# Pages of four sequences weighed and summed by strips during projection and prompt attention, the rest at the end of four turns; page numbers read untested

## The diff under test

1. `w_cmp` and the page table are loaded in `project_qkv` (g == 8). At g == 18, 22, 26 and 30 SP loads 4 pages each, one page of each of the sequences 0 to 3 (`load_strips`), in all pages 0 to 3, and POOL weighs them at the end of its part of the stage.
2. Each head of `prompt_attention` begins with 32 matmuls of 256 columns that sum pages 4h to 4h + 3 of sequences 0 to 3: sequence s has strip s, so nothing is folded, and four pages accumulate in the bank. They go to columns 192 to 447 of banks 6 and 7; DVE copies (h = 0) or adds them into `summed_early`. In heads 0 to 2 SP loads the next 16 pages at granules 4, 6, 8 and 10 of the head and POOL weighs one or two of them after each cut from the seventh granule on. In head 3 SP loads two quarters of selected pages there.
3. In `sample_attention` sequences 0 to 3 read `summed_early`. For sequences 4 to 7 turn t, for t = 0 to 3, sums pages 4t to 4t + 3 of all four sequences, at the turn's end between `pvw` and `fin`; DVE copies or adds them into `vsum`. Turns 4 to 7 sum nothing, and turn 4 is the first to wait for these sums. ACT's `take_sums` is gone, `fin` goes to bank 5, the window comes in one DMA instead of four. SP's order in a turn: page numbers, the fourth quarter after `pv0`, window, new rows and three quarters after `pvw`, then the next strips when the sums are made.
4. Page numbers are read without a test.
5. The eight window copies go to the recurrence, one per pair of heads, at gate load 6, with the wait for them at that stage's end.

The core of the diff:

```diff
@@ -483,15 +483,46 @@
+    qkv_at = w.at
+    qrows = w(DB, 2, P)
+    kT = w(2, 2, NT)
+    wcmp = w(2, HD)
+    table = w(NPG * DB)
+    wcmp_in, table_in = sem("ps_wcmp"), sem("ps_table")
+    EARLY = 4
+    strips = Carve(work, 14696)
+    early_rows = [xT[:, :, :].rearrange("p a t -> p (a t)")[:, 0:2048], xT[:, :, :].rearrange("p a t -> p (a t)")[:, 2048:4096],
+                  strips(2048), oflat[:, 0:2048]]
+    early_slot = [x.rearrange("p (j c) -> p j c", c=KVC) for x in early_rows]
+    early_pages = [sem(f"ep_landed{i}") for i in range(4)]
+    early_weighted = sem("ep_weighted")
+    cmp_pages = a["cache_kv_cmp"][0].rearrange("n t c g d -> n t (c g d)")
+
+    def page_numbers(first, n):
+        numbers = table[0:1, first:first + n].bitcast(I32)
+        return nc.values_load_multi_w_load_instructions(numbers, engines=[mybir.EngineType.SP], min_val=0, max_val=a["cache_kv_cmp"].shape[1] - 1,
+                                                         skip_runtime_bounds_check_because="a page table holds numbers of pages of its cache")[1]
+
+    def strip_numbers(first, turn):
+        return [page_numbers((first + s) * NPG + 4 * turn, 4) for s in range(4)]
+
+    def load_strips(sp, place, signal, numbers, i):
+        for s in range(4):
+            sp.dma_start(place[:, s:s + 1, :], cmp_pages[ds(numbers[s][i], 1), :, :].rearrange("n t c -> t n c")).then_inc(signal, 16)
+
+    def weigh(place, s):
+        x = place[:, s, :].rearrange("p (c g d) -> p c g d", c=2, d=HD)
+        return nc.gpsimd.tensor_tensor(x, x, wcmp.unsqueeze(2).to_broadcast([P, 2, NKV, HD]), ALU.mult)
...
     def project_qkv():
-        v = Carve(work, w.at)
+        v = Carve(work, qkv_at)
...
         held, turned = sem("qkv_held"), sem("qkv_turned")
@@ -527,13 +558,18 @@
-                    if g == 12:
-                        for b in range(DB):
-                            sp.dma_start(o["kv_win_sample"][0, b, 0:WIN - TS].rearrange("t c g d -> t (c g d)"),
-                                         a["cache_kv_win"][0, b, TS:WIN].rearrange("t c g d -> t (c g d)")).then_inc(win_stores, 16)
+                    if g == 8:
+                        for half in range(2):
+                            sp.dma_start(wcmp[64 * half:64 * half + 64], a["w_cmp"][0].rearrange("c l d -> l c d")).then_inc(wcmp_in, 16)
+                        sp.dma_start(table[0:1, :].bitcast(I32), a["page_table"].rearrange("b n -> (b n)").unsqueeze(0)).then_inc(table_in, 16)
+                    if g == 18:
+                        sp.wait_ge(table_in, 16)
+                        numbers = strip_numbers(0, 0)
+                        sp.wait_ge(low_out, 32)
+                    if g in (18, 22, 26, 30):
+                        load_strips(sp, early_slot[(g - 18) // 4], early_pages[(g - 18) // 4], numbers, (g - 18) // 4)
...
-                sp.wait_ge(win_stores, 16 * DB)
@@ -619,6 +655,13 @@
                 pool.wait_ge(low_out, 32)
+                pool.wait_ge(wcmp_in, 32)
+                for i in range(4):
+                    pool.wait_ge(early_pages[i], 64)
+                    for s in range(4):
+                        last = weigh(early_slot[i], s)
+                    last.then_inc(early_weighted, 1)
+                pool.wait_ge(early_weighted, 4)
@@ -794,31 +828,23 @@
-    xT_rows = xT[:, :, :].rearrange("p a t -> p (a t)")
...
     more = [page_rows(left(4 * KVC)) for _ in range(3)]
-    sel_slot = pages[0:4] + [pages[5], more[0], page_rows(qT_rows)]
-    slot = dict(w=pages[4], c0=page_rows(xT_rows[:, 0:2048]), c1=page_rows(xT_rows[:, 2048:4096]), c2=more[1], c3=more[2])
+    sel_slot = early_slot[0:2] + pages[2:4] + [pages[5], more[0], page_rows(qT_rows)]
+    slot = dict(w=pages[4], c0=pages[0], c1=pages[1], c2=more[1], c3=more[2])
...
+    summed_early = strips(KVC)
...
     def load_window(sp, b):
-        for j in range(4):
-            sp.dma_start(slot["w"][:, j:j + 1, :], a["cache_kv_win"][0, b:b + 1, j * P:(j + 1) * P].rearrange("b t c g d -> t b (c g d)")).then_inc(landed["w"], 16)
+        sp.dma_start(slot["w"], a["cache_kv_win"][0, b].rearrange("(j t) c g d -> t j (c g d)", t=P)).then_inc(landed["w"], 16)
@@ -835,6 +861,7 @@
+        WEIGHED = (0, 1, 3, 4, 6, 7, 9, 10, 12, 14, 16)
@@ -869,8 +891,17 @@
                         load_early(sp, n)
-                    if n == 3:
-                        first_pages()
+                    h, step = n // 16, n % 16 - 4
+                    if h < EARLY - 1:
+                        if step == 0:
+                            numbers = strip_numbers(0, h + 1)
+                        if step in (0, 2, 4, 6):
+                            load_strips(sp, early_slot[step // 2], early_pages[step // 2], numbers, step // 2)
+                    else:
+                        if step == 0:
+                            numbers = page_numbers(0, 8)
+                        if step in (0, 2):
+                            load_selected(sp, step // 2, numbers[2 * step:2 * step + 4])
                     if n >= 10 and n % 4 == 2:
@@ -885,6 +916,14 @@
                     nc.gpsimd.tensor_tensor(early_low[n % 4][:, :, :], early_raw[n % 4], early_high[n % 4][:, :, :].bitcast(F32), ALU.subtract).then_inc(early_cut, 1)
+                    h, step = n // 16, n % 16 - 6
+                    if h < EARLY - 1 and step >= 0:
+                        for k in range(WEIGHED[step], WEIGHED[step + 1]):
+                            if k % 4 == 0:
+                                pool.wait_ge(early_pages[k // 4], 64 * (h + 2))
+                            last = weigh(early_slot[k // 4], k % 4)
+                            if k % 4 == 3:
+                                last.then_inc(early_weighted, 1)
@@ -917,7 +956,15 @@
                     pe.wait_ge(DV.sem, DV.before(h))
+                    pe.wait_ge(early_weighted, 4 * h + 4)
                     settled(pe)
+                    for half in range(2):
+                        cols = slice(256 * half, 256 * half + 256)
+                        for i in range(4):
+                            pg = 4 * h + i
+                            for s in range(4):
+                                last = mm(bank[6 + half][32 * s:32 * s + 32, 192:448], const("blocksum")[:, 30 - 2 * pg:62 - 2 * pg], early_slot[i][:, s, cols], start=i == 0, stop=i == 3)
+                    PE.done("sums", last)
                     for u in U:
@@ -1090,6 +1139,9 @@
                     soft(1)
+                    dve.wait_ge(PE.sem, PE.at("sums", h))
+                    sums, made = summed_early.rearrange("p (a b) -> p a b", b=256), psum[:, 6:8, 192:448]
+                    DV.done("sums", tt(sums, sums, made, ALU.add) if h else nc.vector.tensor_copy(sums, made))
                     for u in U:
...
         LAST = DB - 1
+        LATE = DB - EARLY
+
+        def sums_of(b):
+            return (summed_early if b < EARLY else vsum), group(b % EARLY)
@@ -1161,61 +1218,49 @@
-                numbers, others = page_numbers(8, 8), page_numbers(0, 8)
-                load_summed(sp, 2, numbers[0:4])
-                load_selected(sp, 0, others[0:4])
-                load_summed(sp, 3, numbers[4:8])
-                load_selected(sp, 1, others[4:8])
-                others = page_numbers(8, 8)
+                numbers = page_numbers(8, 8)
                 for q in (2, 3):
-                    load_selected(sp, q, others[4 * q - 8:4 * q - 4])
+                    load_selected(sp, q, numbers[4 * q - 8:4 * q - 4])
                 load_window(sp, 0)
+                new_rows(0)
+                numbers = strip_numbers(EARLY, 0)
+                for n in Q:
+                    load_strips(sp, slot[f"c{n}"], landed[f"c{n}"], numbers, n)
                 numbers = page_numbers(NPG, 12)
...
                     load_selected(sp, i, numbers[4 * i - 16:4 * i - 12])
-                new_rows(0)
-                numbers = page_numbers(NPG, 16)
-                sp.wait_ge(summed, 1)
-                settled(sp)
-                for q in Q:
-                    load_summed(sp, q, numbers[4 * q:4 * q + 4])
                 for b in range(LAST):
-                    after = b + 2 < DB
-                    if after:
-                        numbers = page_numbers((b + 2) * NPG, 16)
                     fourth = page_numbers((b + 1) * NPG + 12, 4)
-                    if after:
-                        sp.wait_ge(summed, b + 2)
-                        settled(sp)
-                        load_summed(sp, 0, numbers[0:4])
+                    if b + 1 < LATE:
+                        numbers = strip_numbers(EARLY, b + 1)
                     sp.wait_ge(PE.sem, PE.at("pv0", b))
...
                     load_selected(sp, 4 * b + 7, fourth)
-                    if after:
-                        load_summed(sp, 1, numbers[4:8])
+                    if b + 2 < DB:
+                        others = page_numbers((b + 2) * NPG, 12)
                     sp.wait_ge(PE.sem, PE.at("pvw", b))
...
```

(59 more changed lines are left out.)

58 lines of the change are left out of this document (21 added, 37 removed).

## The computation

```python
def compress(kv_blocks, w_cmp):
    return jnp.einsum('bnlcgd,cld->bncgd', kv_blocks, w_cmp.astype(kv_blocks.dtype))

past_c = pool_cmp[layer, page_table].reshape(DB, nbp, BLOCK, 2, N_KV, HEAD_DIM)
summ = jnp.concatenate([compress(past_c, w_cmp), ...], axis=1)
```

## Baseline

| | us |
|---|---|
| median of 3 runs | 2649.28 |
| the runs, from and to | 2637.55, 2657.93 |
| the profiled execution | 2655.56 |
| its span in the trace | 2653.7 |
| prompt attention in it (252 to 474) | 222 |
| sample attention in it (474 to 774) | 300 |

### One profiled run, no edit

One profiled execution on the slowest core, in us unless ns is written; L12 is line 12 of the kernel. 1 busy time (PEld: TensorE's weight loads), 2 busy tenths in 40 slices (PEclk: granted clock), 3 DMA queues, 4 the chain that ended last, 5 costly groups with the idle time before them and its releaser, 6 DMA issues. The chain is left out here.

```text
span 2653.7 us, 58543 instructions
## 1 busy us (share of the span) xinstructions
PE 2377.8 (90%) x22976; PEld 2154.4 (81%) x22976; DVE 1310.8 (49%) x2433; ACT 974.1 (37%) x1888; POOL 414.0 (16%) x522
## 2 busy tenths in 40 slices
PE   6898999478759998889879899899998999999898
PEld 3897888244439986777769899899998999999898
DVE  3563333124325545665645443766665335666532
ACT  2332444234333343333424232444443223444332
POOL 0001333466610002223220000000000000000000
PEclk9998999789879998999999999999999999999999
DMA  4854333678855521222227452544544444544453
GB/s 151 289 145 130 93 88 91 225 245 292 292 164 164 149 74 47 68 62 71 66 87 247 123 178 65 159 151 142 154 146 126 151 150 128 157 145 144 129 161 102
DMA packets 370463, 381.74 MB, mean 144 GB/s; under 512 B 37690, under 2 KB 329613, under 8 KB 368985
## 3 DMA queue, kind: packets, MB, share of 16 engines
q1 hardware_dynamic: 363956, 358.80, 44.7%
q0 software_dynamic: 1872, 15.73, 1.6%
q10 hardware_dynamic: 4438, 4.40, 0.6%
HBM read 359.17 MB, written 27.94 MB: 146 GB/s over the span
## 5 line engine op out<-in xcount | busy, mean ns | idle before, releaser
L232 DVE TENSOR_TENSOR ffn_lo<-ffn_raw,ffn_hi 128x1024 fp32r<-128x1024 f32 x264 | 319.6, 1223 | 365.7 <-ACT ffn_hi L228 365.4
L228 ACT CAST ffn_hi<-ffn_raw 128x1024 fp32r<-128x1024 f32 x264 | 275.5, 1048 | 557.2 <-PE banks L344 524.6
L344 PE MATMUL banks<-n_hi,ffn_hi 128*128 128x320 f32 x1408 | 437.9, 311 | 14.9 <-DVE ffn_lo L232 14.9
L344 PE MATMUL banks<-n_lo_ffn,ffn_hi 128*128 128x320 f32 x1408 | 436.8, 310 | 0.0
L344 PE MATMUL banks<-n_hi,ffn_lo 128*128 128x320 f32 x1408 | 436.6, 310 | 0.0
L344 PEld LDWEIGHTS banks<-n_hi,ffn_hi 128*128 128x128 f32 x1408 | 265.9, 189 | 16.3 <-issue 16.1
L344 PEld LDWEIGHTS banks<-n_lo_ffn,ffn_hi 128*128 128x128 f32 x1408 | 266.0, 189 | 0.0
L344 PEld LDWEIGHTS banks<-n_hi,ffn_lo 128*128 128x128 f32 x1408 | 265.9, 189 | 0.0
L344 PE MATMUL banks<-g_hi,ffn_hi 128*128 128x320 f32 x704 | 219.9, 312 | 13.5 <-DVE ffn_lo L232 13.5
L344 PE MATMUL banks<-g_lo,ffn_hi 128*128 128x320 f32 x704 | 218.9, 311 | 0.0
L344 PE MATMUL banks<-g_hi,ffn_lo 128*128 128x320 f32 x704 | 218.8, 311 | 0.0
(11 more groups left out here) (471 smaller groups left out, 5399.6 us busy)
## 6 DMA issues: line engine op xcount, KB each, us to landing
ffn_raw<-w_up SPq DMA_DIRECT2D x176, 512.0 KB, 3.7
ffn_raw<-w_down SPq DMA_DIRECT2D x88, 512.0 KB, 3.6
ring_attention<-cache_kv_sel SPq DMA_DIRECT2D x96, 256.0 KB, 4.6
shift_raw<-w_in SPq DMA_DIRECT2D x48, 512.0 KB, 3.7
qkv_raw<-w_in SPq DMA_DIRECT2D x40, 512.0 KB, 4.7
ring_attention<-w_in SPq DMA_DIRECT2D x64, 256.0 KB, 2.9
xT<-cache_kv_cmp SPq DMA_DIRECT2D x64, 256.0 KB, 4.2
work<-cache_kv_cmp SPq DMA_DIRECT2D x64, 256.0 KB, 5.4
```

The source lines that it names most:

```text
L228: self.nc.scalar.copy(self.hi[:, j % 4, :, 0:n], self.raw[:, j % 4, :, 0:n]).then_inc(self.rounded, 1)
L232: self.nc.vector.tensor_tensor(self.lo[:, j % 4, :, 0:n], self.raw[:, j % 4, :, 0:n], self.hi[:, j % 4, :, 0:n].bitcast(F32), ALU.subtract ...
L344: ins = nc.tensor.matmul(out, lhs, rhs, start=first and n == 0, stop=last and n == 2)
```

## Timing with the edit

New time over old: 0.9934, so faster.

The changed kernel takes 2630.6 us (median of 11 runs, 2612.13 to 2643.85) against 2646.43 for the kernel before (11 runs beside them): a ratio of 0.9934, 95% interval 0.9905 to 0.9964. That is 16 us less where the forecast said 44. The profiled execution took 2638.27 us, span 2636.5, and so stands at the slow end of its own runs; so does the profile of the kernel before (2655.56).

What follows compares the result with a forecast made beforehand. TensorE, busy 90% of the span, was taken as the bound, so changes pay only where it idles or crawls. -12.8 + 16.4 - 39.6 + 3.9 - 11.7 = -43.8 took 2655.6 to 2612 us, range 2588 to 2636.

Steps and rivals of the forecast that it cites:

- four rivals: Whole kernel: clock stays up 0.17, POOL in the way 0.15, cuts behind page waits 0.04, first turn no shorter 0.04.
- signs of being right: No projection idle over 5 us, prompt attention 235 to 242, first turn under 42, last four turns without POOL waits.
- Projection: Projection without the window copies: the 10.19 us idle and half the slow 5.3 us after it go, -12.8 us.
- First turn: Sample attention's first turn: keys start at once, sums wait for POOL's weighing, ending at 512.5 against 552.1, -39.6 us.
- Turns 1 to 3: Sample attention: these turns keep sums, 32.5 us each, 97.5 against 93.6, +3.9 us (bounds -4.5 and +12.9).
- Turns 4 to 7: Sample attention: turns without sums, 29 us each, 116 against 127.7, -11.7 us (bounds -6.5 and -24).
- Rival A: Sample attention: the clock stays up, turns take 25.9 and 29.7 us, total 2591 us; chance 0.17.
- Recurrence: Recurrence with one window copy per pair of heads: no cost taken; without cover at most 15.1 us per pair.
- Prompt attention: Prompt attention: added sums on PE cost 15.4 us, plus 1 us for POOL's weighings, +16.4 us.
- Page numbers: SP's reads: a test costs 0.147 + 0.018 us, 256 times, bounding only the first turn; no separate gain counted.
- B: Prompt attention: cuts queue behind POOL's weighings or shared ports hold DVE, 30 us, total 2642 us; chance 0.15.
- C: Prompt attention: weighings waiting for pages block POOL's next cuts twelve times, up to 2682 us; chance 0.04.

Runs made afterwards that it cites:

- e10: The kernel before with one part alone, page numbers read without a test: 2622.2 us, ratio 0.9906.
- e2: The changed kernel with each window copy cut into eight pieces, one behind each gate load of its pair in the recurrence: 2611.7 us, ratio 0.9881.
- e1: The changed kernel with the eight window copies left out: 2610.7 us, ratio 0.9875.
- e7: The changed kernel with the eight whole window copies in the feed-forward block instead of the recurrence: 2613.4 us, ratio 0.9836.
- e5: The changed kernel with prompt attention's pages issued one granule later and their numbers read three granules earlier: 2618.3 us, ratio 0.9865.
- e8: The changed kernel with the run-time test of every page number put back: 2667.3 us, ratio 1.0058.
- e11: The kernel before with untested page numbers and the window copies moved to the recurrence in eight pieces each: 2610.8 us, ratio 0.9845.

## Looking back

### Why the forecast was right and wrong

The sum missed most of the gain. It was made against the profiled execution, 2612 us with a range of 2588 to 2636; the changed kernel's took 2638.27. By medians the forecast takes 6 us off, which makes the top of the range 2630, and 2630.6 was measured. That it ends so near the range is luck: errors of both signs in the parts below. The chance of 0.78 stood on a gain of more than about 1%; 0.66% came, clear of no change by its interval but under that mark, and by none of the four rivals. All that the forecast named as signs of being right came too (the projection's idle gone, prompt attention of 235 to 242 us, sums of 3.5 to 4 us a head, a first turn under 42 us), since every one of them looks at a stage that was costed.

- **Projection, right** (-12.8, measured -12.9): the idle of 10.19 us and the slow stretch behind it are gone, and four pages at a time hold up no weights.
- **First turn, right** (-39.6): it takes 38.3 us instead of 78.1. The chain is the one that was forecast, from SP's issues to POOL's weighings, which were to run from 491.6 to 511.2:

```profile
489.92 9.87 POOL L515 TENSOR_TENSOR ring_attention<-ring_attention,work 128x512 f32<-128x512 f32 x8 [22.66 <-DMA ring_attention<-cache_kv_cmp]
499.75 9.88 POOL L515 TENSOR_TENSOR work<-work 128x512 f32<-128x512 f32 x8
```

A read of four numbers took 0.30 us, not 0.94, so SP began to issue the pages at 481.47 instead of 484.2; POOL had its first four 8.5 us after that instead of 7.4. The two errors cancel in part. PE waits 0.35 and 3.83 us for POOL's weighing ahead of the sums, where the forecast had some ten. That all of this gain belongs to the strips was wrong: e10 takes 12 us off this turn, and 27.7 off sample attention, without them.
- **Turns 1 to 3, right in their sum** (97.5, measured 97.0; single turns 29.8 to 34.7 where 32.5 was taken). **Turns 4 to 7**: 29 each, measured 30.0 and from the second on 30.7, at a clock of 0.80. The last turn of before was the row for it, and it should have been taken as it stands. Rival A (the clock stays up) did not come.
- **Recurrence, wrong.** The step that failed is "I take nothing": it looked for what the copies could hold up among the stage's loads, found the gate's weights four ahead, and was right about those. It did not ask what else uses the DMA engines there. PE's instructions do, 65 blocks in 400 us. The two bounds, nothing and 15.1 us a pair, did hold the 23.2 us, but the range was drawn as if nothing were sure. By the runs this step is worth 14 to 26 us of the 28 that were missed (0.9934 against 0.9881, 0.9875 and 0.9836 of e2, e1 and e7).
- **Prompt attention, right in its sum by luck** (+16.4, measured +13.1). Two errors of like size cancel. The first: 15.4 us were taken "because the idle ahead of the sums stays". The idle stayed (1.26 us in heads 2 to 4, as before), the sums take 3.6 us a head (296.75 to 300.34 in the second) where 3.84 was forecast, and the fall of the clock behind a head's start stayed away all the same. Where the second head's start was followed by 6.9 us at 0.51 before, it now reads

```profile
300.30:315.00 14.70, 13.42 (x102) 12.20 (x98) 6.49 (x18) 5.22 (x16) 4.75 (x4) 1.00 0.54 163
```

That is the term's lower bound, 0.4 us a head or 1.6 in all, and in e5, where nothing else stands in the way, prompt attention is 224.6 against the 223.3 of before. The second: the idle of 1.3 to 1.8 us a head, 6.4 us in all, and three falls of 3.4 us behind it, which cost half of that, 5.1 us. The forecast counted "2 us of issuing" and asked only whether the pages would be in time for POOL; the load of the next granule, behind them on the same queue, was not counted. The three amounts, 1.6, 6.4 and 5.1, add up to about what was measured.
- **Page numbers, wrong.** "SP is the bound only in the first turn, where the reads above already go without" fails twice. It left out that the first turn of before had its tests to lose, 12 us in e10, and that later turns lose 3.5 to 6 us where they were long (e10); and e8 shows what tests do in prompt attention. A test was priced by itself, 0.147 + 0.018 us; in the trace of e8 one takes 0.26 with what lies around it, sixteen in a row 4 us, and each row stood ahead of a load.
- **Rivals B and C** did not occur. POOL's only wait in prompt attention is for ACT's rounding, none for a page:

```profile
POOL early_low L918 <- ACT early_high L1035: 103.1, 36, 14.8
```

C's mechanism was there, on another queue: not POOL's cuts behind a wait for pages, but SP's weight loads behind the issue of pages. B's contention was there too, and cost nothing on the path: DVE's copy of 24 columns between two heads, 0.178 us in each head of before, took 1.37 us beside a cut on POOL (294.81 to 296.10), and PE's idle at the head's start is 1.26 us as before. The Trainium skill's "SBUF — State Buffer", Who interferes with whom, has that lock between DVE and POOL, and here the trace agrees: the copy ends with the cut. Which of the two came first it does not show; their records start 0.06 us apart. DVE is busy 95.68 us of 237 now, 82.75 of 222 before, with five more instructions.

```profile
294.75 1.37 DVE L1096 COPY ring_attention<-work 128x24 f32<-128x24 f32 x1
```

- **Left open**: the 5 us of "the rest". Low clock there grew from 71.6 to 85.3 us, and it did so in e11 too (rest 1271.7 us), which has no strips.

### What to carry to other kernels

A transfer that is moved into a stage with idle DMA engines is held against everything that uses them there, PE's instruction blocks among it; here a megabyte in one piece ahead of a block that PE needed within some 5 us stopped PE at three of eight places, and in eight pieces it was free. On a queue that issues loads, look at what stands behind a block of new issues and who waits for that, not only at whether the new data are in time. And take a change apart before believing in its main idea: here a line that was counted at nothing made the whole gain, and the main idea made none until its loads were moved by one step of a loop and its reads by three. Signs of being right that look only at the stages that were costed cannot show what was left out.

### What the runs showed of the hardware

- Instruction blocks of 16 KB come on a DMA queue of their own (65 blocks, 1.06 MB, in 421 us of the recurrence), and no block came in the first 4.6 us behind a copy of 1 MB, sent as 16 packets of 64,512 bytes of 2.4 to 3.7 us each, in any of eight cases. The Trainium skill's "Runtime: NRT & Kernel Launch", Instruction fetch mechanics, says that a sequencer fetches the next 16 KiB block on its own DMA queue while it works on the current one, and that the cost of crossing into it is mostly hidden. The block's size agrees with the trace. Hidden it was not: PE stood idle for 1.50 to 2.42 us behind three of the copies, and for 1.3 to 2.6 us at five blocks of the kernel before.
- An idle of 1.3 to 2.4 us in the middle of a busy stretch can cost far more than itself: behind it the granted clock was at 0.50 for 3.4 to 17.1 us. It can also cost nothing more: behind 1.89 us in the kernel before the clock stayed at 1.00.
